# Down product of a feed-forward layer in Strassen's form, on one Trainium2 core

## The edit

Two blocks f now make one pair, 11 pairs in all. For the eight prompt row tiles, two row tiles x two blocks f times two blocks f x two column halves is a 2 x 2 block product, and is made with seven products of 128 x 128 x 512 instead of eight (Winograd's variant of Strassen's form); the ninth row tile ("rest") is done in the ordinary way.

- gate_up: activations of even f are kept in SBUF (`kept`); with those of the odd f, VectorE makes four sums (`sums`), and seven slots of 256 columns are stored per pair and half of the rows, instead of four. The first tap of the convolution moves from VectorE to ScalarE (`tap_last`). The ring of split weight units has 10 places instead of 12.
- down: there are 24 visits of a pair of row tiles, each with seven products. 20 of the visits sum over two pairs in PSUM, and the four at k = 0 and k = 11 hold one pair. Three PSUM banks serve a visit; some products are added on top of another one in its bank after VectorE has read it. VectorE takes four additions per visit, two tensors of 128 x 1024 and one more, and one of 128 x 512.
- Per pair, VectorE makes four more weight forms (`weight_sum`) and the low parts of forms 5 and 7 (`weights_later`); GpSimd makes the low parts of the other six, ScalarE all high parts.
- The eight prompt rows are finished in the last two visits and behind them.

```diff
+VISITS = [(k, q) for k in range(PAIRS + 1) for q in ((2, 3) if k % 2 == 0 else (0, 1))]
+pairs_at = lambda k: [i for i in (k - 1, k) if 0 <= i < PAIRS]
+PRODUCTS = {1: (0, 0), 2: (1, 2), 3: (6, 3), 4: (2, 7), 5: (5, 4), 6: (3, 6), 7: (4, 5)}
+def product_order():
+    order = [("rest", 0, 0), ("rest", 0, 1)]
+    for v, (k, _) in enumerate(VISITS):
+        order.append(("p", v, 1))
+        order += [("p", v - 1, 7)] if v else []
+        order += [("p", v, 5), ("p", v, 2)]
+        order += [("p", v - 1, 4)] if v else []
+        order += [("p", v, 6), ("p", v, 3)]
+        if v % 2 and k % 2 == 0 and 0 < k < PAIRS - 1:
+            order += [("rest", k // 2, side) for side in range(2)]
+    n = len(VISITS) - 1
+    return order + [("rest", len(RESTS) - 1, 0), ("p", n, 7), ("p", n, 4), ("rest", len(RESTS) - 1, 1)]
...
+        def sums(t):                       # gate_up, VectorE
...
+            order.link(dve.tensor_tensor(ends[:, 0, :], a21, a22, ALU.add))
+            order.link(dve.tensor_tensor(a21, a11, a21, ALU.subtract))
+            order.link(dve.tensor_tensor(a11, ends[:, 0, :], a11, ALU.subtract))
+            dve.tensor_tensor(ends[:, 1, :], a12, a11, ALU.subtract).then_inc(sums_done, 1)
...
+    def weight_sum(self, dve, i, step):
...
+            u = dve.tensor_tensor(raw[:, 4:6, :], raw[:, 1:4:2, :], raw[:, 0:2, :], ALU.subtract)
...
+            u = dve.tensor_tensor(raw[:, 6, :], raw[:, 3, :], raw[:, 4, :], ALU.subtract)
...
+            u = dve.tensor_tensor(raw[:, 7, :], raw[:, 2, :], raw[:, 6, :], ALU.subtract)
...
+    def weights_later(self, dve, i, n):    # forms 5 and 7
+        x = W_LATER[n]
+        hi, lo = self.weights(i)
+        self.w_hi.wait(dve, 5 * i + W_GROUP[x] + 1)
+        dve.tensor_tensor(lo[:, x, :], self.mem_raw[f"w{i % 3}_lo"][:, x, :], hi[:, x, :].bitcast(F32), ALU.subtract)\
+           .then_inc(self.w_later.sem, 1)
...
+    def unit_low(self, dve, n, half):      # 7 x 128 columns
...
+        def product(v, n):
+            k, q = VISITS[v]
+            slot, form = PRODUCTS[n]
+            b = base[v % 2] + {2: 0, 5: 2, 3: 2}.get(n, 1)
...
+            elif n in (6, 3):
+                added.wait(pe, summed_at[("s", v, 1)])
+            elif n == 7:
+                added.wait(pe, summed_at[("s", v, 3)])
+            elif n == 4:
+                added.wait(pe, summed_at[("s", v, 2)])
...
+                mm = mm3g(pe, ps[:, b, :], [y[:, slot, rows] for y in tiles.unit(u)], [y[:, form, :] for y in tiles.weights(i)],
+                          n in (1, 2, 5) and at == 0, at == len(pairs) - 1)
...
+        def add(v, n):                     # VectorE
...
+            if n == 1:
+                dst, src = x[:, 0:4:2, :], ps[:, b + 1:b + 3, :]
+            elif n == 2:
+                dst, src = x[:, 0:4:2, :], ps[:, b:b + 2, :]
+            elif n == 3:
+                dst, src = x[:, 3, :], ps[:, b + 1, :]
+            else:
+                dst, src = x[:, 1:4:2, :], ps[:, b + 1:b + 3, :]
+            dve.tensor_tensor(dst, src, dst, ALU.add).then_inc(added.sem, 1)
...
+        ends = {("s", final - 1, 1): [(invert, 0), (invert, 1)], ("s", final - 1, 3): [(finish, 0)],
+                ("s", final, 1): [(finish, 1), (invert, 2), (invert, 3)], ("s", final, 3): [(finish, 2)],
+                ("rest", LAST_REST, 0): [(finish, 3), (invert, 4), (invert, 5)],
+                ("s", final, 2): [(finish, 4), (gain_half, 0)]}
...
+                    if n == 1 and k:
+                        for u in units_at(k):
+                            tiles.unit_low(dve, u, 1)
+                    elif n == 3 and k and k + 1 < PAIRS:
+                        for step in range(3):
+                            tiles.weight_sum(dve, k + 1, step)
+                elif n == 1 and k < PAIRS:
+                    for u in units_at(k + 1):
+                        tiles.unit_low(dve, u, 0)
+                elif n == 3 and k + 1 < PAIRS:
+                    for x in range(2):
+                        tiles.weights_later(dve, k + 1, x)
```

More of the change, by code:

```diff
@@ L418, in build @@
         sb = lambda n, s, d=F32: top.enter_context(nc.sbuf_tensor(n, s, d))
-        pb = [top.enter_context(nc.psum_tensor(f"bank{2 * i}", [P, 2, 512], F32)) for i in range(4)]
-        bank = [pb[i // 2][:, i % 2, :] for i in range(8)]
+        ps = top.enter_context(nc.psum_tensor("banks", [P, 8, 512], F32))
+        pb = [ps[:, 2 * i:2 * i + 2, :] for i in range(4)]
+        bank = [ps[:, i, :] for i in range(8)]
         const = sb("ident", [P, P])
@@ L2198, in back, with gate_up @@
     return Done
-def gate_up(nc, a, o, mem, half, done, tiles, ident, plain, bank, act_a, sem, block):
+def gate_up(nc, a, o, mem, half, done, tiles, ident, plain, bank, act_b, act_r, old, sem, block):
     SX = LB + 2
@@ L2247, in store @@
             f, p = divmod(t, 2)
+            i = f // 2
             sp.wait_ge(a_ready, 2 * (t + 1))
[L2249 to L2258, removed]
+            if f % 2 == 0:
+                sp.dma_start(act_b[i, p][:, 0, :], kept[p][:, 0:2 * P]).then_inc(first_stored[p].sem, 16)
+                if p == 0:
+                    sp.dma_start(act_r[i][:, 0, :], kept[p][:, 4 * P:5 * P]).then_inc(first_stored[p].sem, 16)
+            else:
+                sp.dma_start(act_b[i, p][:, 1:3, :], gc[p][:, 0:4 * P].rearrange("p (k n) -> p k n", k=2))\
+                  .then_inc(second_stored[p].sem, 16)
+                if p == 0:
+                    sp.dma_start(act_r[i][:, 1, :], gc[p][:, 4 * P:5 * P]).then_inc(second_stored[p].sem, 16)
@@ new lines, in store_sums, with load_x @@
+        def store_sums(t):
+            f, p = divmod(t, 2)
+            i = f // 2
+            sp.wait_ge(sums_done, f + p)
+            sp.dma_start(act_b[i, p][:, 3:5, :], kept[p][:, 0:4 * P].rearrange("p (k n) -> p k n", k=2))\
+              .then_inc(sums_stored[p].sem, 16)
+            sp.dma_start(act_b[i, p][:, 5:7, :], ends[:, :, :]).then_inc(sums_stored[p].sem, 16)
+        def load_x(q):
+            for k, c in enumerate(ROW_PAIRS[q]):
+                x = tiles.mem[f"x{q}"]
+                sp.dma_start(x[:, 0:4:3, :] if k == 0 else x[:, 1:3, :], half.res[c].rearrange("p (s c) -> p s c", s=2))\
+                  .then_inc(half.x_loaded[c], 16)
@@ L2266, in down_head, with down_second @@
+        def down_second():
+            half.made_wait(sp, last - 1, 6)
+            load_x(2)
+            load_x(3)
             tiles.load_w(sp, 1)
-            load_x(range(5))
+            load_x(0)
         last = QUADS - 1
@@ L2277, in _ @@
             if t == QUADS - 2:
-                down_head(sp)
+                down_head()
             if t:
                 store(t - 1)
[L2281 to L2284, removed]
+                if t == QUADS - 1:
+                    down_second()
+                if (t - 1) // 2 % 2:
+                    store_sums(t - 1)
+        Done.kept_rows(sp, 0)
+        Done.blocks(sp, 0, 0)
+        tiles.load_unit(sp, 2)
+        half.made_wait(sp, last, 4)
+        load_x(1)
+        half.made_wait(sp, last, 6)
+        tiles.load_unit(sp, 1)
+        tiles.load_rest(sp, 1)
         store(QUADS - 1)
@@ L2295, in _ @@
             half.unit_lo(pool, n)
-        for f in tiles.HEAD:
-            tiles.weights_low(pool, f)
+        for i in range(6):
+            tiles.weights_low(pool, 0, i)
+            if i == 3:
+                tiles.rest_low(pool, 0)
     @block.scalar
@@ L2322, in copy_u2, with tap_last @@
             act.activation(u2[:, 0:n], bank_a(t)[:, 0:n], ACT.Copy).then_inc(u2_done, 1)
+        def tap_last(t):
+            f, p = divmod(t, 2)
+            out = gc[p][:, 0:2 * NP2[p]]
+            scale, bias = taps[:, f, 2:3], taps[:, f, 3:4]
+            if t == 0:
+                act.wait_ge(zeroed, 1)
+                act.wait_ge(small_in, 16)
+            if p:
+                act.wait_ge(cached, f + 1)
+            if f and f % 2:
+                act.wait_ge(a_ready, 2 * (t - 1))
+            elif f:
+                second_stored[p].wait(act, PER_PAIR[p] * (f // 2))
+                act.wait_ge(sums_done, f - 1 + p)
+            act.wait_ge(c21_done, t + 1)
+            n = 2 * NP2[p] if p == 0 else PROMPT - ROW0[p]
+            u = act.activation(out[:, 0:n], gp[:, ROW0[p] + 2:ROW0[p] + 2 + n], ACT.Identity, bias=bias, scale=scale)
+            if p:
+                u = act.activation(streams(out[:, n:]), gs[:, :, 2:2 + LB], ACT.Identity, bias=bias, scale=scale)
+            u.then_inc(tapped.sem, 1)
         def gelu(t):
@@ L2378, in _ @@
             elif t == QUADS - 2:
[L2379 to L2381 removed]
+                tiles.rest_high(act, 0)
+            elif t == QUADS - 1:
+                half.made_wait(act, t - 1, 5)
+                for i in range(2, 5):
+                    tiles.weights_high(act, 0, i)
             elif p == 0 and t:
@@ L2497, in conv @@
                 dve.wait_ge(cached, f + 1)
[L2498 to L2502, removed]
             dve.wait_ge(c21_done, t + 1)
```

(110 more changed lines are left out.)

418 lines of the change are left out of this document (300 added, 118 removed).

## What the kernel has to compute

```python
def _conv_ffn(h, conv_st, w_g, w_u, conv_w, conv_b, w_d):
    g = h @ w_g                       # 1152 x 1024 times 1024 x 2816
    u = h @ w_u
    gp = jnp.concatenate([conv_st.astype(g.dtype), g], axis=1)
    gc = conv_b + sum(conv_w[j] * gp[:, j:j + L] for j in range(FFN_CONV))
    y = (jax.nn.gelu(gc) * u) @ w_d   # the down product: 1152 x 2816 times 2816 x 1024
    return y, gp[:, -(FFN_CONV - 1):]
...
x = x + y
y_out = _rmsnorm(x, norm_f)
```

## Baseline

| | before |
|---|---|
| median of 3 runs | 1403.08 us |
| span of the profiled execution | 1400.4 us |
| TensorE matmul busy | 1363.7 us (97%), 9267 matmuls |
| VectorE busy | 776.8 us (55%) |
| ScalarE busy | 471.4 us (34%) |
| GpSimd busy | 520.4 us (37%) |
| chain that ended last | TensorE 92%, VectorE 3% |

### Profiler output for the unedited kernel

The page is one execution under the profiler, slowest core; times in us unless marked ns, Lnnn a source line. Parts: engine busy times, 40 slices in busy tenths (PEclk is TensorE's granted clock), DMA queues, the critical chain, the costliest instruction groups (busy, mean ns, idle before and its releaser), DMA issues.

```text
span 1400.4 us, 23237 instructions
## 1 busy us (share of the span) xinstructions
PE 1363.7 (97%) x9267; PEld 1236.0 (88%) x9267; DVE 776.8 (55%) x1401; ACT 471.4 (34%) x970; POOL 520.4 (37%) x496
## 2 busy tenths in 40 slices
PE   7999999999999999988999999999999999999997
PEld 6988888889998788878999999999999888888886
DVE  4444131457642455798666666666666576333435
ACT  6341242234332144664333333333333351120212
POOL 5130342457642344543444434344443261120200
PEclk9999999999999999999999999999999999999999
DMA  6222632244336765221212222121212671130203
GB/s 246 70 81 83 214 116 82 88 164 153 111 102 233 263 210 177 71 85 57 85 58 85 74 70 88 63 86 57 85 68 74 226 283 64 64 128 26 103 15 120
DMA packets 81754, 158.56 MB, mean 113 GB/s; under 512 B 6967, under 2 KB 42579, under 8 KB 81135
## 3 DMA queue, kind: packets, MB, share of 16 engines
q1 hardware_dynamic: 81503, 157.01, 32.4%
q10 hardware_dynamic: 144, 0.07, 0.0%
HBM read 110.71 MB, written 46.34 MB: 112 GB/s over the span
## 4 chain that ended last, share of the span: by engine, by line
PE 92%; DVE 3%; DMA 1%; ACT 1%; issue 1%; POOL 1%; SPq 0%; DVEq 0%; ACTq 0%; POOLq 0%
PE bank L93 17%; PE bank L95 17%; PE bank L94 17%; PE bank L110 11%; PE bank L112 11%; PE bank L111 11%; PE bank L2033 1%; PE bank L1225 1%; PE bank L1282 1%; PE bank L1300 1%; PE bank L1986 1%; DMA m_t_in<-scratch_pT 1%; PE bank L2016 1%; PE bank L2045 0%; PE bank L2015 0%
## 5 line engine op out<-in xcount | busy, mean ns | idle before, releaser
L307 POOL TENSOR_TENSOR w_lo<-w_raw,w_hi 128x512 fp32r<-128x512 f32 x75 | 109.1, 1468 | 165.4 <-ACT w_hi L302 165.4
L2747 DVE TENSOR_TENSOR d_x<-bank,d_x 128x512 f32<-128x512 f32 x126 | 85.2, 688 | 136.9 <-PE bank L95 136.8
L930 POOL TENSOR_TENSOR w_lo<-w_raw,w_hi 128x1024 fp32r<-128x1024 f32 x33 | 79.0, 2408 | 134.4 <-ACT w_hi L1007 134.4
L110 PE MATMUL bank<-f_t_hi,w_hi 128*128 128x256 f32 (+1 forms) x412 | 121.4, 295 | 4.4 <-ACT f_u L2322 2.5
L111 PE MATMUL bank<-f_t_lo,w_hi 128*128 128x256 f32 (+1 forms) x412 | 121.1, 294 | 0.0
L112 PE MATMUL bank<-f_t_hi,w_lo 128*128 128x256 f32 (+1 forms) x412 | 121.0, 294 | 0.0
L93 PE MATMUL bank<-w_hi,p_h1T_hi 128*128 128x512 f32 x288 | 114.0, 396 | 0.9 <-POOL w_lo L930 0.9
L93 PE MATMUL bank<-w_hi,d_a_hi 128*128 128x512 f32 x288 | 113.8, 395 | 0.0
L94 PE MATMUL bank<-w_lo,d_a_hi 128*128 128x512 f32 x288 | 113.7, 395 | 0.0
L95 PE MATMUL bank<-w_hi,d_a_lo 128*128 128x512 f32 x288 | 113.6, 395 | 0.0
L94 PE MATMUL bank<-w_lo,p_h1T_hi 128*128 128x512 f32 x288 | 113.0, 392 | 0.0
(11 more groups left out here) (323 smaller groups left out, 3659.7 us busy)
## 6 DMA issues: line engine op xcount, KB each, us to landing
w_raw<-in_w SPq DMA_DIRECT2D x81, 512.0 KB, 4.5
e_a_lo<-scratch_act SPq DMA_DIRECT2D x22, 576.0 KB, 6.9
scratch_pN<-p_n_out SPq DMA_DIRECT2D x36, 256.0 KB, 2.1
c_lo<-in_w SPq DMA_DIRECT2D x16, 512.0 KB, 6.5
scratch_act<-c_hi SPq DMA_DIRECT2D x22, 320.0 KB, 2.1
scratch_pT<-p_t_out SPq DMA_DIRECT2D x36, 192.0 KB, 1.9
scratch_act<-c_lo SPq DMA_DIRECT2D x22, 256.0 KB, 2.0
p_arena<-in_x SPq DMA_DIRECT2D x9, 512.0 KB, 6.0
```

Of the source, the lines that this page charges most:

```text
L110: pe.matmul(out, stat[0], mov[0], start=start, stop=False, skip_group_check=True)
L307: pool.tensor_tensor(lo, self.unit_source(n), hi.bitcast(F32), ALU.subtract).then_inc(self.unit_split, 1)
L930: pool.tensor_tensor(w_lo[:, i % NS_, :], raw[:, i % 2, :], w_hi[:, i % NS_, :].bitcast(F32), ALU.subtract).then_inc(g["piece_split"], 1)
L2747: dve.tensor_tensor(x, bank[DOWN_BANKS[n % 8]], x, ALU.add).then_inc(added.sem, 1)
```

## A guess before measuring

The prediction took TensorE to bound the kernel wherever the change acts. From 1403.1 us it took off 30.6 for matmuls and added 4 for stalls, 5 for the end and 3 for the transition: 1384.5 us, 1374 to 1397 in 8 of 10 cases.

## Measured

New time over old: 1.0076, so slower.

The kernel after the change takes 1414.17 us (median of 4 runs, 1411.94 to 1415.42), against 1403.16 us before: a ratio of 1.0076, 95% interval 1.0061 to 1.0090. It is slower by about 11 us, although 132 of 9267 matmuls are gone.

A forecast was written before the change was run, and what follows sets the result against it.

The forecast's parts named there:

- 132 matmuls x 0.2315 us = 30.6 us go: In down: matmuls fall from 1188 to 1056, and the 132 that go save 30.6 us, all on the path.
- VectorE is 88% full in down and costs 4 us of stalls: In down: VectorE works 19.6 us per pair against TensorE's 22.2; TensorE's waits for the bank sum to 4 us.
- the strongest way to the other side: In down: collisions with GpSimd stretch VectorE to 25 us a pair, 275 us, 1411 us in all; any slower result 0.08.
- the transition costs 3 us more: Between gate_up and down: eight weight forms and a seven-slot unit to split before the first visit add 3 us.
- The prediction's own term: At the transition: splitting eight weight forms and a seven-slot unit before the first visit, 3 us more.
- gate_up costs nothing: In gate_up: VectorE 68% and ScalarE 35% busy; a tap leaves VectorE, four small sums come on, no change expected.
- VectorE runs 5 us late at the end: At the end: scaling eight rows beside some 10 us of additions in the last 15 us of products, 5 us late.
- the 11 us of the prediction: At the end of the kernel before: time taken to lie behind the last matmul, 11 us.

## Looking back

### Why the prediction was wrong

The main cause: at the hand-over from gate_up to down, TensorE stood and ran slowly for most of the time that the 132 dropped matmuls had taken. From 1125 to 1200 us, in the first visits of down (a visit is the seven products of one pair of row tiles), it stood 19.7 us, where it had stood none before, and ran nine matmuls slowly (1.8 us more); about half of the 8.8 us by which gate_up grew lies in its last quads. For 16.6 us of the whole the order of the work is shown to be the cause, not its amount: with the order around the hand-over mended, the first tap of two quads back on VectorE and the seven-product form kept, the kernel took 1398.0 us (ratio 0.9958 to the kernel before), where the change as given took 1414.2 us (1.0076). What the hand-over still costs in that kernel, and what the end costs, no run that does the whole work won back beyond doubt.

Point by point:

- That 132 matmuls x 0.2315 us = 30.6 us go was right. In the middle of down TensorE runs at the old rate (433 matmuls in 100 us, 432 before), with fewer to run in all.
- That VectorE is 88% full in down and costs 4 us of stalls had the load nearly right (84% in the window from 1200 to 1300 us) and the cost wrong: TensorE ran 777 matmuls from 1200 to 1380 us, 776 before. Giving VectorE no, two or four low parts of weights left the time at 1413.5, 1414.2 and 1410.5 us. This also refutes the strongest way to the other side as the prediction put it, a VectorE-bound product at 25 us a pair with 1411 us in sum: it named nearly the measured time for a cause that isn't there, which is luck.
- That the transition costs 3 us more is the step that failed. It was sized by the work to be split before the first visit, and left out what stands ahead of what in each queue. (a) In SyncE's queue, a store that VectorE waits for stood behind six loads of x rows and two of weights, and landed after 9.9 us. Moved ahead of them it landed after 2.4 us, and the kernel gained 5.8 us. (b) In ScalarE's program the high parts of the first weights, with a wait of 3.2 us for their DMA, stood ahead of a copy that the next quad needs. Changing places gave 5.6 us. (c) The second weights and the units were queued behind x rows that are needed later. With (a), (b), the tap and the sums mended, this order still cost 5.2 us. (d) VectorE made sums of the second weights ahead of the first addition. Moving them, with the store already moved, gave nothing: a stall of 11.5 us became one of 6.7 and one of 5.6, since the next limit was the load of a unit of activations for the second pair of visits, which took 14.2 us to land. The prediction's own term is there too, beside these: with the order mended, a gap of 6.6 us is left, and what stands ahead of its end is VectorE's own work, 3.2 us of it low parts for the first visits. No run moved this work, so what it costs stays open.
- The long stall also lowered TensorE's clock. Behind the gap of 14.7 us the matmuls came 0.43 us apart for nine of them, at a granted clock of 0.5, or 1.2 GHz: 1.8 us that no count of work has. Behind a gap of 3.3 us near the end six more ran so (1.2 us), and behind one of 3.5 us none.
- That gate_up costs nothing was wrong by its end and its start. It lasts 517.3 us against 508.5, and half of the 8.8 us lies in its last quads: with ScalarE's order changed there it lasts 512.9 us. The moved tap costs 1.4 us at the start of gate_up in the trace (32.1 and 30.7 us with the tap on ScalarE and on VectorE), and moving it back changed the total by no more than the spread (1411.5 us). Another wait at the start, for GpSimd's low part of a unit, grew from 1.6 to 2.3 us whichever engine has the tap. The rest was not taken apart.
- That VectorE runs 5 us late at the end was right in kind and too small. The stretch behind the last matmul grew by 3.9 us, from 8.7 to 12.6 (the 11 us of the prediction counted from the last matmul of the chain, which wasn't the last of all), and TensorE stood 4.2 us before it and ran six matmuls slowly: some 9 us. With the scaling of the eight rows left out, 5.3 us came back. Moving half of that scaling to GpSimd and ScalarE gave 2 us on the median at first (1411.9 us, not parted from 1414.2) and nothing on top of the mended transition (1397.1 against 1398.0 us).

Added up over the profiled executions, 1.3 us came on before gate_up, 8.8 in it, 21.5 in the first visits of down, 5.4 in the last ones and 3.9 behind them: 40.9 us lost against 30.6 gained, which leaves 10.3 of the 12.4 us by which the span grew. Of the 16.6 us that were won back, 5.8 belong to the store, 5.6 to ScalarE's order and 5.2 to the loads, each good to some 2 us. In the mended kernel TensorE still waits 15.7 us in down, 11.5 of them up to 1200 us and 4.2 at the end.

### What to carry to other kernels

When a stage gets cheaper but its first tiles need more preparation, price the hand-over by following the queues in order (what stands ahead of each store, copy and load that someone waits for), and not only by summing the work. Put stores that free a buffer ahead of bulk loads, and loads in the order in which they are used. A busy share of 84% on a helper engine says nothing against it as long as the slack lies before each wait; if one stall is removed and another appears behind it, look for the load that the second one waits for.

### What was not expected of the hardware

A VectorE operation with two SBUF inputs (128x512, the low part of a weight form) took 677 ns in all 28 cases when GpSimd was idle, and 1546 ns on average in the 14 cases beside GpSimd's own low parts, while additions from PSUM stayed at 1220 to 1221 ns for 1024 columns in both kernels. So handing GpSimd more work saved VectorE less than the work was worth: with four low parts a pair on VectorE they took 17.4 us of 180, and with two of the four on GpSimd the other two took 21.1. The units' low parts went the other way, from 42.6 to 32.3 us, and VectorE's load in all fell only from 157.5 to 150.2 us.

A 256 KB store took 2.6 us to land in the median of 22. With 4 MB of loads issued just ahead of it, it took 9.9 us; issued ahead of the same loads, 2.4 us.
